# A hybrid attention and retention layer: q and k transposed by DMA, the state product over zero-padded tiles, and the order at both ends of the main stage

### What is the reference?

```python
h = rmsnorm(x, norm_g)
aq, ak, av, az, rq, rk, rv, rz = split(h @ w_in)          # 2816 columns
a = sliding_window_attention(aq, ak, av, sinks) * silu(az)
# retention, per chunk of 128 tokens and per head (q, k: 64 wide, v: 128 wide)
q, k = rotate_pairs(rq, cos, sin), rotate_pairs(rk, cos, sin) / 8
sc      = (q @ k.T) * decay_in
o       = sc @ v + (q @ state) * q_dec
state   = state * chunk_decay + (k * k_dec).T @ v
r = groupnorm(o) * gn_gain * silu(rz)
out = rmsnorm(x + concat(a, r) @ w_out, final_g)
```

### What does the change do?

R becomes one DMA transpose of a tile that holds q and k twice, once with the odd and once with the even heads of each pair left zero, and stands earlier in the order. The state product uses the padded tiles, accumulates both heads of a pair in one bank, and updates the state with two operations; for the last chunk it is left out. The prefix keeps its rotated keys in buffers of its own. The last prefix keys' norm is computed after the first main q projection. At the end, output projections and stores get an order of their own, the last mix is transposed on TensorE, and the last store goes out in two halves.

```diff
-    order=[("T", None, -1), ("load", -9, -3), ("tload", -3, -4), ("M", None, 2), ("store", None, 4), ("GF", 2, None),
-           ("PV", None, 1), ("OR", None, 1), ("KV", None, 1), ("O", None, 3), ("G", 1, None), ("R", None, 0), ("SC", None, 0),
+    order=[("T", None, -1), ("load", -9, -3), ("tload", -3, -4), ("R", None, 0), ("M", None, 2), ("store", None, 4), ("GF", 2, None),
+           ("PV", None, 1), ("OR", None, 1), ("KV", None, 1), ("O", None, 3), ("G", 1, None), ("SC", None, 0),
...
-    qk, b_qk = slots("qk", 4, [128, 512], BF16)
-    kT, b_kT = slots("kT", 2, [128, 2, 128], BF16)
-    qTp = [[sb(f"qTp{i}_{r}", [128, 2, 128], BF16) for r in range(2)] for i in range(2)]
+    qkp_all = sb("qkp", [128, 2 * 1024 + 128], BF16)
+    qkp = [qkp_all[:, i * 1024:(i + 1) * 1024] for i in range(2)]
+    qkT, b_qkT = slots("qkT", 2, [128, 8, 128], BF16)
+    qk_pre = [PT[1][i // 2][:, (i % 2) * 512:(i % 2 + 1) * 512] for i in range(4)]
...
+    S.add("pool", lambda e: e.memset(qkp_all[:], 0.0), writes=b_qk)
...
 def ev_rot(c, bank, bb, nqk):
+        if nqk == 2:
+            q0 = (c % 2) * 1024
+            o5 = qkp_all[:, q0:q0 + 1152].rearrange("p (r x) -> p r x", r=2)[:, :, 0:512].rearrange(
+                "p r (a x) -> p a r x", a=4)
+            oo = [o5[:, :, :, t * 32:(t + 1) * 32] for t in range(2)]
...
 def st_P_prefix(c):
             ev_sqk(c, bank, bb)
-            norm_k(c)
 def st_P_main(c, part):
                   reads=[bb], writes=[b_sqq[0]])
+            if c == NP:
+                S.cur_chunk = c - 1
+                norm_k(c - 1)
+                S.cur_chunk = c
 def st_R(c):
-        for j in range(4):
-            S.add("pe", lambda e, j=j: e.transpose(pb[:, j * 128:(j + 1) * 128], qk[c % 4][:, j * 128:(j + 1) * 128],
-                                                   ident_bf[:]),
-        S.add(cp(kT[s2][:].rearrange("p a b -> p (a b)"), pb[:, 256:512]), reads=[bb], writes=[b_kT[s2]])
-        for r in range(2):
-            S.add(cp(qTp[s2][r][r * 64:(r + 1) * 64, :, :].rearrange("p a b -> p (a b)"),
-                     pb[r * 64:(r + 1) * 64, 0:256]),
+        S.add("sp", lambda e: e.dma_start_transpose(out=qkT[c % 2][:], in_=qkp[c % 2]),
+              reads=[b_qk[c % 2]], writes=[b_qkT[c % 2]], dmaq=f"tq{c % 2}", cost={"sp": 1.25, "dma": 4.0})
 def st_KV(c):
+        if c == NT - 1:
+            return
         for j in range(2):
-            S.add("pe", lambda e, j=j: e.matmul(bank[:, j * 256:(j + 1) * 256],
-                                                lhsT=qk[c % 4][:, 256 + j * 128:256 + (j + 1) * 128], rhs=rvv[:, j],
-                                                start=True, stop=True),
+            for r in range(2):
+                q = r * 2 + j
+                S.add("pe", lambda e, j=j, r=r, q=q: e.matmul(
+                    bank[:, j * 128:(j + 1) * 128], lhsT=qkp[c % 2][:, r * 512 + (2 + j) * 128:r * 512 + (3 + j) * 128],
+                    rhs=rv[c % 3][:, q * 128:(q + 1) * 128], start=(r == 0), stop=(r == 1)),
-        S.add(tt(Sst[:].rearrange("p a b -> p (a b)"), Sst[:].rearrange("p a b -> p (a b)"), cdtab[:], ALU.mult),
-        for r in range(2):
-            S.add("dve", lambda e, r=r: e.tensor_tensor(out=Sst[r * 64:(r + 1) * 64, :, :],
+        for j in range(2):
+            S.add("dve", lambda e, j=j: e.scalar_tensor_tensor(
+                out=Sst[:, j, :], in0=Sst[:, j, :], scalar=cdtab[:, j * 128:j * 128 + 1], in1=bank[:, j * 128:(j + 1) * 128],
+                op0=ALU.mult, op1=ALU.add), reads=[bb, b_S, b_constB], writes=[b_S])
...
 def st_M(c):
+        if c == NT - 1:
+            bank, bb = alloc("A")
+            pb = bank.bitcast(BF16)
...
+            S.add(cp(mixT[s2][:], pb[:, 0:1024], ("dve",)), reads=[bb], writes=[b_mixT[s2]])
+            return
 def st_O(c):
+        if c == NT - 1:
+            for h in range(2):
+                hs = slice(h * 512, (h + 1) * 512)
+                S.add("dve", lambda e, hs=hs: e.scalar_tensor_tensor(out=yy[s2][:, hs], in0=yy[s2][:, hs], scalar=st[:, 2:3],
...
 def st_store(c):
+        if c == NT - 1:
+            for h in range(2):
...
+                S.add("sp", dma(out_d[m * CH:(m + 1) * CH, hs], yy[s2][:, hs]), reads=[b_yl[h]], dmaq=f"sl{h}")
+            return
...
         for name, off_pre, off in order:
+            if t >= NT - 1:
+                if name in ("O", "store") and t > NT - 1:
+                    continue
+                if name == "M" and t - off == NT - 1:
+                    continue
+                if name == "GT" and t == NT - 1:
+                    run_stage("store", NT - 4)
+                    run_stage("O", NT - 3)
+                if name == "G" and t == NT:
+                    run_stage("O", NT - 2)
+                    run_stage("M", NT - 1)
+                    run_stage("store", NT - 3)
+                    run_stage("store", NT - 2)
+                    run_stage("O", NT - 1)
+                    run_stage("store", NT - 1)
```

More of the change, by code:

```diff
@@ L428, in build_program @@
     rotw, b_rotw = slots("rotw", 1, [128, 512], F32)
-    qk, b_qk = slots("qk", 4, [128, 512], BF16)
-    kT, b_kT = slots("kT", 2, [128, 2, 128], BF16)
-    qTp = [[sb(f"qTp{i}_{r}", [128, 2, 128], BF16) for r in range(2)] for i in range(2)]
-    b_qTp = [Buf(f"qTp{i}") for i in range(2)]
+    qkp_all = sb("qkp", [128, 2 * 1024 + 128], BF16)
+    qkp = [qkp_all[:, i * 1024:(i + 1) * 1024] for i in range(2)]
+    b_qk = [Buf(f"qk{i}") for i in range(2)]
+    qkT, b_qkT = slots("qkT", 2, [128, 8, 128], BF16)
     rv, b_rv = slots("rv", 3, [128, 512], BF16)
@@ L440, in build_program @@
     b_PT = [[Buf(f"PT{i}_{u}") for u in range(2)] for i in range(2)]
+    qk_pre = [PT[1][i // 2][:, (i % 2) * 512:(i % 2 + 1) * 512] for i in range(4)]
+    b_qk_pre = [Buf(f"qkpre{i}") for i in range(4)]
     sqq, b_sqq = slots("sqq", 1, [128, 512], BF16)
@@ L468, in build_program @@
     b_Gbf, b_GT = b_yy
+    b_yl = [Buf("yyl0"), Buf("yyl1")]
     stat2, b_stat2 = slots("stat2", 2, [128, 4], F32)
@@ L488, in alloc_pair @@
         return ps_all[:, i * 512:(i + 2) * 512], [b_bank[i], b_bank[i + 1]]
-    qnames = ["pe", "act", "dve", "pool", "const", "constB", "cs0", "cs1", "dkt", "th0", "th1", "tm0", "tm1"]
+    qnames = ["pe", "act", "dve", "pool", "const", "constB", "cs0", "cs1", "dkt", "th0", "th1", "tm0", "tm1", "sl0", "sl1", "tq0", "tq1"]
     qnames += [f"ws{i}" for i in range(NST)]
@@ L556, in build_program @@
         memset_all(Vaug[i], 2.0, b_Vaug[i])
-    for i in range(2):
-        for r in range(2):
-            memset_all(qTp[i][r], 0.0, b_qTp[i])
+    S.add("pool", lambda e: e.memset(qkp_all[:], 0.0), writes=b_qk)
     for t, b in zip(xs + yy, b_xs + b_yy):
@@ L728, in ev_rot @@
         if nqk == 2:
-            t3, q3 = tbx(c), c % 4
+            t3, b_o = tbx(c), b_qk[c % 2]
         else:
-            t3 = q3 = (c // 2) % 4
+            t3 = (c // 2) % 4
+            b_o = b_qk_pre[t3]
         src = bank[:, 0:512].rearrange("p (g t i) -> p g t i", g=8, t=2)
@@ L738, in ev_rot @@
         w = rotw[0][:, 0:wd].rearrange("p (g t i) -> p g t i", g=ng, t=2)
-        o = qk[q3][:, w0:w0 + wd].rearrange("p (g t i) -> p g t i", g=ng, t=2)
+        if nqk == 2:
[3 more added lines that the diff above has]
+            oo = [o5[:, :, :, t * 32:(t + 1) * 32] for t in range(2)]
+            spl = lambda v: v.rearrange("p (a r) i -> p a r i", r=2)
+        else:
+            o5 = qk_pre[t3][:, 0:wd].rearrange("p (g t i) -> p g t i", g=ng, t=2)
+            oo = [o5[:, :, t, :] for t in range(2)]
+            spl = lambda v: v
         S.add("dve", lambda e: e.tensor_tensor(out=u, in0=src, in1=cC.unsqueeze(2).to_broadcast([128, ng, 2, 32]),
@@ L745, in ev_rot @@
               reads=[bb, b_tb[t3]], writes=[b_rotw[0]])
[L746 to L749, removed]
+        S.add(tt(oo[0], spl(u[:, :, 0, :]), spl(w[:, :, 1, :]), ALU.subtract),
+              reads=[b_rotu[0], b_rotw[0]], writes=[b_o])
+        S.add(tt(oo[1], spl(w[:, :, 0, :]), spl(u[:, :, 1, :]), ALU.add),
+              reads=[b_rotu[0], b_rotw[0]], writes=[b_o])
     def ev_rv(c, bank, bb, c0=0):
@@ L844, in st_R @@
     def st_R(c):
-        s2 = c % 2
-        bank, bb = alloc("A")
-        pb = bank.bitcast(BF16)
-        for j in range(4):
-            S.add("pe", lambda e, j=j: e.transpose(pb[:, j * 128:(j + 1) * 128], qk[c % 4][:, j * 128:(j + 1) * 128],
-                                                   ident_bf[:]),
-                  reads=[b_qk[c % 4], b_const], writes=[bb])
-        S.add(cp(kT[s2][:].rearrange("p a b -> p (a b)"), pb[:, 256:512]), reads=[bb], writes=[b_kT[s2]])
-        for r in range(2):
-            S.add(cp(qTp[s2][r][r * 64:(r + 1) * 64, :, :].rearrange("p a b -> p (a b)"),
-                     pb[r * 64:(r + 1) * 64, 0:256]),
-                  reads=[bb], writes=[b_qTp[s2]])
+        S.add("sp", lambda e: e.dma_start_transpose(out=qkT[c % 2][:], in_=qkp[c % 2]),
```

(53 more changed lines are left out.)

### Where does the old version spend its time?

How to read it: one execution, slowest core, us unless ns; L and a number is a source line. 1 busy time by engine, 2 the same in 40 slices (tenths; PEclk the granted TensorE clock), 3 DMA queues, 4 the chain that set the end, 5 groups by cost and what they waited for, 6 DMA issues and landing times.

```text
span 671.7 us, 19097 instructions; the slowest of 8 cores (661.8 to 671.7 us)
## 1 busy us (share of the span) xinstructions
PE 607.1 (90%) x5059; PEld 372.0 (55%) x5059; DVE 525.8 (78%) x1047; ACT 414.8 (62%) x732; POOL 204.3 (30%) x264
## 2 busy tenths in 40 slices
PE   0697869797899999999999999999999999999974
PEld 0464646555555555566555556566555655555541
DVE  0687877556678888888888888788888888888874
ACT  4776877564446756766666567666676675665532
POOL 2644432212212323322322322323333332332230
PEclk9997879798899999999999999999999999999978
DMA  7999997723324444535625446637356353414113
GB/s 191 337 311 337 325 307 226 248 64 80 80 64 111 110 113 126 131 77 133 135 65 159 111 99 124 128 95 131 101 130 147 101 132 101 112 49 111 49 48 110
DMA packets 89337, 94.14 MB, mean 140 GB/s; under 512 B 68624, under 2 KB 69008, under 8 KB 89232
## 3 DMA queue, kind: packets, MB, share of 16 engines
q1 hardware_dynamic: 89232, 92.93, 50.4%
HBM read 59.88 MB, written 16.78 MB: 114 GB/s over the span
## 4 chain that ended last, share of the span: by engine, by line
PE 78%; DMA 5%; issue 5%; DVE 5%; ACT 4%; POOL 2%; SPq 1%; DVEq 0%; POOLq 0%; ACTq 0%
PE ps L708 34%; PE ps L1018 16%; PE ps L714 11%; PE ps L871 4%; PE ps L948 2%; PE ps L904 2%; DMA dkt<-dk_pre 2%; DMA fg_rep_s<-fg_rep 2%; PE ps L701 1%; DMA wstage<-w_o 1%; PE ps L994 1%; PE ps L990 1%; ACT PT L874 1%; PE ps L929 1%; PE ps L849 1%
## 5 line engine op out<-in xcount | busy, mean ns | idle before, releaser
L708 PE MATMUL ps<-Wa,hT 128*128 128x512 bf16 (+2 forms) x1032 | 169.5, 319 | 2.2 <-DVE hT L512 2.2
L708 PEld LDWEIGHTS ps<-Wa,hT 128*128 128x128 bf16 x1032 | 89.8, 100 | 59.9 <-issue 2.6
L708 PE MATMUL ps<-Wb,hT 128*128 128x512 bf16 x512 | 115.7, 379 | 1.9 <-ACT sqk L771 1.9
L1018 PE MATMUL ps<-Wo,mixT 128*128 128x512 bf16 x512 | 116.0, 380 | 0.0
L880 POOL TENSOR_SCALAR_AFFINE_SELECT PT<-PT 128x1024 bf16<-128x1024 bf16 x63 | 81.2, 1301 | 52.3 <-ACT PT L874 52.3
L1001 POOL TENSOR_TENSOR gns<-gns,neghalf 128x4 f32<-128x4 f32 x32 | 33.0, 1031 | 174.8 <-DVE gns L999 174.7
L1018 PEld LDWEIGHTS ps<-Wo,mixT 128*128 128x128 bf16 x512 | 50.3, 98 | 54.6 <-issue 1.0
L708 PEld LDWEIGHTS ps<-Wb,hT 128*128 128x128 bf16 x512 | 48.5, 98 | 56.1 <-issue 2.9
L874 ACT ACTIVATE PT<-ps,negC 128x1024 bf16<-128x1024 f32 x64 | 71.1, 1113 | 4.3 <-DVE negC L782 3.8
L680 ACT ACTIVATE junk<-xs 128x1025 bf16<-128x1025 f32 x64 | 67.5, 1055 | 2.7 <-DMA xs<-x_all 1.3
L714 PEld LDWEIGHTS ps<-hT,Wb 128*128 128x128 bf16 x1024 | 63.9, 102 | 5.7 <-issue 2.5
(11 more groups left out here) (126 smaller groups left out, 1009.3 us busy)
## 6 DMA issues: line engine op xcount, KB each, us to landing
xs<-x_all SPq DMA_DIRECT2D x64, 512.0 KB, 8.3
out<-yy SPq DMA_DIRECT2D x32, 512.0 KB, 3.1
wstage<-w_r SPq DMA_DIRECT2D x16, 640.0 KB, 11.5
tb<-tabs SPq DMA_DIRECT2D x32, 256.0 KB, 4.6
wstage<-w_o SPq DMA_DIRECT2D x8, 512.0 KB, 7.1
wstage<-w_k SPq DMA_DIRECT2D x2, 512.0 KB, 6.6
gate<-cs_pre SPq DMA_DIRECT2D x2, 512.0 KB, 13.0
fg_rep_s<-fg_rep SPq DMA_DIRECT2D x1, 512.0 KB, 11.5
```

The source lines that it names most:

```text
L708: S.add("pe", lambda e, kb=kb: e.matmul(bank[:, c0:c0 + n], lhsT=hT[c % 2][:, kb * 128:(kb + 1) * 128], rhs=W[:, kb, w0:w0 + n], start=(kb ...
L1018: S.add("pe", lambda e, kb=kb, bank=bank, half=half: e.matmul(bank[:, 0:512], lhsT=mixT[s2][:, kb * 128:(kb + 1) * 128], rhs=Wo[:, kb, hal ...
```

### What were the times without the change?

| what | value |
|---|---|
| time, median of 3 runs | 671.64 us (670.05 to 704.31) |
| the profiled execution | 673.29 us, span of its slowest core 671.7 us |
| spans and granted clocks of the 8 cores | 661.8 to 671.7 us, 0.965 to 0.980 |
| busy over the span | PE 607.1, PEld 372.0, DVE 525.8, ACT 414.8, POOL 204.3 us |
| from 320 to 640 us (main chunks) | PE 317.4, DVE 272.7, ACT 203.7, POOL 94.7 us; granted clock 1.00; DMA share 0.45 |
| from 640 to 651 us | PE 6.5 us; granted clock 0.75 |
| from 651 to 672 us | PE 11.5 us; granted clock 0.83 |
| start of R's transposes in two chunks that follow each other | 274.61 and 290.86 us |
| DMA transposes, median from issue to landing | hT 3.1 us (x30), mixT 3.4 us (x32) |

### What was expected?

The prediction took TensorE to bound the main chunks and a chain to bound the tail. From 671.6 us it subtracted 7 (main chunks), 4 (end of prefix) and 5 (tail) for 655.6 us, range 648 to 666.

### What happened to the run time?

The kernel now needs 2.5% less time.

The changed kernel takes 654.58 us (median of 4 runs, 653.18 to 655.9) against 671.96 us of the kernel before in the same comparison: a ratio of 0.9753, 95% interval 0.9721 to 0.9786. The ratios here compare only runs in which all cores kept their usual granted clock; one of the four runs of the kernel before (704.31 us) did not and is left out. The profiled execution took 653.37 us, its slowest core 651.8 us.

The account below looks back on a forecast made before the run.

Parts of the forecast that it names:

- the end of the prefix: End of prefix: TensorE's 3.65 us wait for the last keys' square goes; with the clock, 4 us.
- the main chunks: Main chunks: four q and k transposes leave TensorE's stream, 0.22 us per chunk, 7 us for 32 chunks.
- the end of the kernel: Tail: one projection moves into TensorE's idle time, the buffer wait goes, the last store is halved; 5 us.
- VectorE and ScalarE have room: Main chunks: only what leaves TensorE's stream counts, since VectorE and ScalarE are not the limit.
- period of 16.25 us: Main chunks: TensorE starts one chunk every 16.25 us, busy 317.4 of 320 us at full clock.
- the state product: Main chunks: it keeps its TensorE columns, two of 256 against four of 128; counted as nothing.
- the evictions of q and k: Main chunks: some 2 us of ScalarE and VectorE evictions per chunk go, off the path.
- The norm of the last prefix keys: End of prefix: TensorE's wait goes behind the next q projection; with the clock, 4 us.
- the chain of 7.34 us of projections: Tail: output projections after masks and last values; one of about 3.5 us moves into idle time during the masks.
- The strongest way to the other side: Main chunks: crowded SyncE queue delays hT or mixT, 0.4 us wait per chunk, about 668 us; within 2% had chance 0.35.

### Why was the prediction right, and which terms were not?

The time was forecast as 655.6 us and is 654.58 us, but the terms missed in both directions and cancelled, so that the total came this close is luck. By the marks in TensorE's stream, means of 8 cores: the end of the prefix gave 4.9 us (forecast 4), the main chunks 11.2 us (forecast 7), the end of the kernel 1.8 us (forecast 5).

The main cause of the result is the main stretch: 11.2 of the 17.9 us of span. It has two sources. The larger was forecast rightly: the four transposes of q and k leave TensorE's full stream, and a chunk without waits goes from 15.78 to 15.56 us, 6.8 us over 31 periods. With only these transposes put back the period was 15.78 us again. The stretch then grew from 493.4 to 500.3 us.

The other source, 4.4 us, was not forecast. The prediction said that only what leaves TensorE's stream counts and that VectorE and ScalarE have room; its period of 16.25 us hid a wait of TensorE on ScalarE, and it did not reckon with such waits going. The periods of the 26 middle chunks show them go: 4.7 us above the plain period before, 0.6 us after. What removed them is open. The DMA transposes and the padded state product together, without the other parts, left 1.8 us of them. Out of the changed kernel, putting the transposes back returned 1.0 us, putting the old state update back about 1.5 us, and putting copies like the evictions back nothing.

The term that was wrongly put at nothing is the state product: it "keeps its columns", so "I count nothing there". TensorE's columns are indeed the same, but the padded product lets VectorE update the state with two operations of 339 ns instead of three of 557, 415 and 415 ns. With only the old update put back into the changed kernel, the stretch grew from 493.4 to 500.2 us, the end from 33.0 to 38.2 us, and the ratio to the kernel before went from 0.9753 to 0.9932. VectorE was busy 85% of the time in the kernel before (272.7 of 320 us), and the prediction took that as room. Yet in the last chunk with the old update the softmax shift stood behind work that could wait, TensorE idled 3.87 us for the exponential that needs it, and the projection after it ran slower. Much of this price is waits at both ends of the main stretch that the kernel before did not have, so it is not a part of the 11.2 us: the two amounts, 6.9 us for the transposes and 6.8 us for the update, add to more than that. Whether the longer operations or the newly planned order cost it is open.

That the evictions of q and k lay off the path fits the runs: with three copies per chunk of the same size put back on ScalarE the kernel stayed at a ratio of 0.9751. Their size was taken too high: 384 + 2 x 379 ns of ScalarE per chunk before, 1.1 us and not 2.

The norm of the last prefix keys was sized about rightly inside the whole change: the first gate product starts 4.9 us earlier, and 2.2 to 4.2 us earlier in the later comparisons, between kernels with and without the move that ran together. The reason held too; TensorE's wait for the square of the keys fell from 3.65 to 0.26 us, and the granted clock around it, 0.50 before, is 1.00. But the norm moved alone gave a ratio of only 0.9975, 1.7 us; the two stretches behind it were 1.6 us longer there.

The end was sized wrongly. The forecast took the chain of 7.34 us of projections as what binds and moved one of them away. What binds is the last chunk's own mix: values, gating, norm, transposes, copy. With the last projection freed from that wait (it read the mix of the chunk before) the end took 30.0 us on average instead of 33.0 us. Part of this is the clock. On two cores of the changed kernel every projection ran at full clock, 3.6 us, and the end took 31.1 us. On two the last projection took 5.2 to 5.3 us, and the end 32.6 and 32.8 us. On the other four an earlier projection was slow too, 4.85 to 4.93 us, and the end took 34.1 us. So of the 5 us expected, 1.8 arrived; by these numbers about 1.9 us went to the lower clock (33.0 - 31.1) and about 1.1 us to the wait (31.1 - 30.0), a split that was worked out and not tried by itself. The new order of the end alone even made the kernel slower, 1.0043: TensorE's transposes of q and k then waited 2.21 us for a PSUM bank that a late gate operation held, and the projection behind them took 4.96 to 6.11 us.

The strongest way to the other side, late transposes because of a crowded DMA queue, did not come: a third DMA transpose per chunk could have made the input's or the mix's arrive late, but all three kinds landed in 3.1 us, at a DMA share of 0.52 from 320 to 600 us (0.45 from 320 to 640 us before).

### What carries over to other kernels?

On an engine without gaps, a removed instruction is worth its step to the next start, here 0.055 us for a transpose whose row says 219 ns: the period fell by 0.22 us for four of them, 6.8 us over the main stretch against 7 forecast. On the engines beside it, look at where the one small operation that others wait for stands in their order, and not at their busy share: a free 15% of VectorE did not keep TensorE from waiting. Parts of a change that touch the order of several engines need not add: alone the DMA transposes with the padded state product, the moved norm and the order of the end gave 0.9900, 0.9975 and 1.0043, and together 0.9753. The largest gap is at the end of the kernel, which the parts alone made longer by 1.5, 0.6 and 2.3 us and all together shorter by 1.8 us.

### What did the runs show of the hardware?

The clock at the end differs between cores of one execution that run the same program, also after the same gaps. TensorE's timeline of the changed kernel around the last projection, first of core 0, then of core 2:

```profile
638.63 0.61 PE L1018 MATMUL ps<-ident_bf_s,mix 128*128 128x128 bf16 x8 [0.78 <-DVE mix L520]
640.62 3.61 PE L1030 MATMUL ps<-Wo,mixT 128*128 128x512 bf16 x16 [1.39 <-DVE mixT L515]
```

```profile
630.98 0.61 PE L1018 MATMUL ps<-ident_bf_s,mix 128*128 128x128 bf16 x8 [0.77 <-DVE mix L520]
632.98 5.17 PE L1030 MATMUL ps<-Wo,mixT 128*128 128x512 bf16 x16 [1.39 <-DVE mixT L515]
```

Both cores wait 0.8 us and then 1.39 us, and the sixteen products then take 3.61 us on one and 5.17 us on the other. The granted clock from 640 to 644 us on core 0 is 1.00, from 632 to 636 us on core 2 it is 0.59; the two levels are 1.2 and 2.4 GHz, and 0.59 is a stretch that had both. Six of the eight cores ran the last projection in 5.2 to 5.3 us and two in 3.61 us. So a gap ahead of a projection can be paid again in the projection, here with 1.6 us; what decides on which cores is open.

A small VectorE operation can take three times its time beside GpSimd. Timeline of the changed kernel with the four transposes put back on TensorE:

```profile
626.58 1.09 POOL L892 TENSOR_SCALAR_AFFINE_SELECT PT<-PT 128x1024 bf16<-128x1024 bf16 x1
626.64 1.30 DVE L520 TENSOR_TENSOR qkp<-rotu,rotw 128x256 bf16<-128x256 f32 x1 [0.17 <-DVE rotw L754]
...
628.05 0.43 DVE L520 TENSOR_TENSOR qkp<-rotw,rotu 128x256 bf16<-128x256 f32 x1
```

The first rotation output starts 0.06 us after the mask and takes 1.30 us; its twin of the same shape, with no mask running, takes 0.43 us. The Trainium skill, "SBUF — State Buffer", section "SBUF: two separate sides", says that VectorE operations with two SBUF inputs and GpSimd operations that read SBUF take a shared pair of ports as an exclusive lock, and that the later one waits for the whole of the earlier. By that rule the twin's 0.43 us would start at GpSimd's end, 627.67 us, and end at 628.10; the trace has 627.94, so it agrees within 0.2 us. The changed kernel shows it more often: on its slowest core first rotation outputs with 0.43, 0.54, 0.60 and 0.94 us of a mask left took 0.71, 0.81, 0.88 and 1.22 us, that is, they ended 0.27 to 0.28 us after the mask.
